# Two-layer streaming encoder: weight columns loaded in blocks, a convolution half merged, states loaded ahead

**Profile.** One profiled execution on the slowest core, in us unless ns is written; L12 is line 12 of the kernel. 1 busy time (PEld: TensorE's weight loads), 2 busy tenths in 40 slices (PEclk: granted clock), 3 DMA queues, 4 the chain that ended last, 5 costly groups with the idle time before them and its releaser, 6 DMA issues.

```text
span 2206.6 us, 23517 instructions; the slowest of 8 cores (2181.7 to 2206.6 us)
## 1 busy us (share of the span) xinstructions
PE 1134.2 (51%) x7285; PEld 696.0 (32%) x7285; DVE 1085.4 (49%) x2431; ACT 527.0 (24%) x979; POOL 236.7 (11%) x383
## 2 busy tenths in 40 slices
PE   0136555555556464656556555645454656544424
PEld 0024333333333242424333333324242424321312
DVE  1054555555554546454555555454655454552432
ACT  0022223232322222222223231222222222311211
POOL 1201010101010101001010101010101001010020
PEclk9966676767667556666666766667676767657656
DMA  9900000000000000000000000000000000001010
GB/s 171 158 7 4 3 18 0 20 1 20 1 20 0 20 1 19 1 19 1 10 11 0 20 1 20 1 19 1 20 1 20 1 20 1 11 7 43 4 45 24
DMA packets 20534, 42.02 MB, mean 19 GB/s; under 512 B 1775, under 2 KB 11247, under 8 KB 20411
## 3 DMA queue, kind: packets, MB, share of 16 engines
q0 software_dynamic: 5760, 15.75, 4.6%
q1 hardware_dynamic: 12267, 16.11, 2.3%
q10 hardware_dynamic: 2384, 8.65, 1.2%
HBM read 45.69 MB, written 10.56 MB: 25 GB/s over the span
## 4 chain that ended last, share of the span: by engine, by line
PE 42%; DVE 27%; issue 11%; ACT 10%; DMA 6%; POOL 3%; DVEq 1%; ACTq 0%; another core or an unknown queue 0%; POOLq 0%; SPq 0%
PE psb L555 21%; DVE t_yc L701 5%; PE psb L632 4%; DMA t_Wab<-wab 2%; PE psb L542 2%; ACT t_Pb L894 2%; DVE t_xT L548 2%; DVE t_xnA L531 2%; ACT t_xT L545 1%; DVE t_yc L561 1%; PE psb L906 1%; PE psb L1063 1%; PE psb L710 1%; POOL t_gt L566 1%; ACT t_junk L560 1%
## 5 line engine op out<-in xcount | busy, mean ns | idle before, releaser
L632 PE MATMUL psb<-t_xTA,t_Wab 128*128 128x128 bf16 (+1 forms) x1632 | 221.0, 242 | 0.0
L555 PE MATMUL psb<-t_Wic,t_xT 128*128 128x512 bf16 (+1 forms) x544 | 179.5, 448 | 25.6 <-DVE t_xT L548 21.7
L555 PE MATMUL psb<-t_Wab,t_xTA 128*128 128x512 bf16 (+3 forms) x544 | 168.3, 438 | 21.0 <-DVE t_xTA L548 18.3
L701 DVE SCALAR_TENSOR_TENSOR t_yc<-t_ub,t_par,t_yc 128x128 f32<-128x128 f32 (+1 forms) x612 | 168.4, 340 | 0.0
L542 PE MATMUL psb<-t_identb,t_xnA 128*128 128x128 bf16 (+1 forms) x136 | 29.4, 302 | 260.4 <-DVE t_xnA L531 260.4
L632 PEld LDWEIGHTS psb<-t_xTA,t_Wab 128*128 128x128 bf16 x1632 | 155.3, 109 | 14.4 <-issue 1.0
L710 PE MATMUL psb<-t_cst,t_yc 128*128 128x128 f32 (+1 forms) x204 | 64.1, 427 | 185.3 <-DVE t_yc L561 183.9
L542 PE MATMUL psb<-t_identb,t_b16a 128*128 128x128 bf16 (+1 forms) x544 | 75.3, 297 | 153.5 <-DVE t_b16a L980 114.3
L542 PEld LDWEIGHTS psb<-t_identb,t_b16a 128*128 128x128 bf16 (+1 forms) x544 | 57.1, 140 | 167.9 <-issue 167.9
L555 PE MATMUL psb<-t_Woc,t_xT 128*128 128x512 bf16 (+1 forms) x272 | 94.3, 523 | 25.5 <-DVE t_xT L548 23.1
L555 PE MATMUL psb<-t_Woab,t_xT 128*128 128x512 bf16 (+1 forms) x272 | 96.2, 532 | 21.9 <-ACT t_xT L545 19.8
(11 more groups left out here) (248 smaller groups left out, 2685.5 us busy)
## 6 DMA issues: line engine op xcount, KB each, us to landing
t_xt<-xp ACTq DMA_DIRECT2D x16, 512.0 KB, 3.4
yp<-t_xt SPq DMA_DIRECT2D x16, 512.0 KB, 2.6
t_Wab<-wab POOLq DMA_DIRECT2D x8, 834.0 KB, 32.7
t_Wic<-wic POOLq DMA_DIRECT2D x8, 512.0 KB, 19.2
t_Woab<-woab POOLq DMA_DIRECT2D x8, 256.0 KB, 26.0
t_Woc<-woc POOLq DMA_DIRECT2D x8, 256.0 KB, 10.3
t_Sm<-sb SPq DMA_DIRECT2D x8, 256.0 KB, 2.9
sbs<-t_Sm SPq DMA_DIRECT2D x4, 256.0 KB, 2.3
```

The source lines that it names most:

```text
L555: op("pe", lambda e, k=k: e.matmul(pb[0:NT, 0:ncols], lhsT=lhs[:, k, 0:NT], rhs=W[:, k, c0:c0 + ncols], start=(k == 0), stop=(k == 7)), re ...
L632: op("pe", lambda e, k=k, ch=ch, cc=cc, pb=pb: e.matmul(pb[:, cc * NT:(cc + 1) * NT], lhsT=Wab[:, k, CBQ + ch * 128:CBQ + (ch + 1) * 128], ...
L701: op("dve", lambda e, uv=uv, yv=yv, ch=ch, j=j: e.scalar_tensor_tensor(out=yv, in0=uv(j), scalar=cw[:, ch * 4 + j:ch * 4 + j + 1], in1=yv, ...
```

**Timings so far.**

| what | value |
|---|---|
| time, median of 3 runs | 2190.86 us (2188.02 to 2195.47) |
| the profiled execution: its own time / its span | 2208.23 us / 2206.6 us |
| spans of the 8 cores in it | 2181.7 to 2206.6 us |
| busy PE / VectorE (DVE) / ScalarE (ACT) / GpSimd (POOL) | 1134.2 / 1085.4 / 527.0 / 236.7 us |
| shares of the chain that ended last | PE 42%, DVE 27%, issue 11%, ACT 10%, DMA 6%, POOL 3% |
| PE idle before L710 (transposes of the convolution) | 185.3 us, of which 183.9 us ended by DVE L561 |
| a load of the state (Sm from sb), issue to landing, median | 2.9 us, 8 of them |
| a store of the state (Sm to sbs), issue to landing, median | 2.3 us, 4 of them |

**Computes.**

```python
def ab_layer(h, ...):
    z = rms_norm(h, norm_g) @ w_in            # w_in: 1024 x 3336, "Wab" in the kernel
    a_q, a_k, a_v, a_g, b_qkv, b_g, b_beta, b_alpha = split_cols(z, AB_WIDTHS)
    ...
    o_a = o_a.reshape(Bn, T, A_WIDTH) * jax.nn.silu(a_g)
    c, new_hist = causal_conv(b_qkv, conv_hist, conv_w)      # 4 taps, 1536 channels, SiLU
    bq, bk, bv = jnp.split(c, 3, axis=-1)
    ...
    o_b, s_new = gated_delta_rule(bq, bk, bv, beta, g, s0.astype(f32), chunk)
    o_b = rms_norm(o_b, o_norm).astype(h.dtype).reshape(Bn, T, B_WIDTH) * jax.nn.silu(b_g)
    y = h + jnp.concatenate([o_a, o_b], axis=-1) @ w_out
    return y, (new_k, new_v, s_new.astype(h.dtype), new_hist)

def pool_layer(h, ...):
    z = rms_norm(h, norm_g) @ w_in
    ...
    y = h + (mixed * jax.nn.silu(gate)) @ w_out
```

**Change tried.** Wab is loaded in six blocks of columns, eight DMAs each (48 in place of 8), and each projection waits for its own block alone. The record of stream C now begins before the second half of the convolution, so that this half is merged with A of the next tile; C has three PSUM banks and A two. In the sample tile the four states are loaded once, into four buffers (Sm and three that are free by then), right after the merge of X and Y, and are updated and stored from there; the second load of each state is gone.

```diff
--- before.py
+++ after.py
@@ -461,7 +461,15 @@
                 S.dma("pool", dst3[:, c, :], src[:, c * N:(c + 1) * N], writes=[wk])
             return keys
         WK = {}
-        WK[id(Wab)] = load_weight(wab, Wab, NAB, "Wab")
+        WKB = {}
+        for (c0_, n_) in ((CQ, 512), (CKV, 264), (CAG, 512), (CBG, 512), (CBQ, 768), (CBQ + 768, 768)):
+            ks = []
+            for c in range(8):
+                wk = "Wab_%d_%d" % (c0_, c)
+                ks.append(wk)
+                S.dma("pool", Wab[:, c, c0_:c0_ + n_], wab[:, c * NAB + c0_:c * NAB + c0_ + n_], writes=[wk])
+            WKB[c0_] = ks
+        WK[id(Wab)] = [k for ks in WKB.values() for k in ks]
         WK[id(Woab)] = load_weight(woab, Woab, 1024, "Woab")
         WK[id(Wic)] = load_weight(wic, Wic, 2048, "Wic")
         WK[id(Wgrp)] = load_weight(wgrp, Wgrp[:].rearrange("p a b n -> p (a b) n"), 256, "Wgrp")
@@ -553,7 +561,7 @@
             pb, pk = bank()
             for k in range(8):
                 op("pe", lambda e, k=k: e.matmul(pb[0:NT, 0:ncols], lhsT=lhs[:, k, 0:NT], rhs=W[:, k, c0:c0 + ncols], start=(k == 0), stop=(k == 7)),
-                   reads=[lhskey] + WK[id(W)], writes=[pk], acc=(k > 0))
+                   reads=[lhskey] + (WKB[c0] if (W is Wab and c0 in WKB) else WK[id(W)]), writes=[pk], acc=(k > 0))
             return pb, pk
 
         def silu2(dst, z, zkey, tmp, tmpkey, dstkey, NT, n):
@@ -630,7 +638,7 @@
                     ch = c4 * 4 + cc
                     for k in range(8):
                         op("pe", lambda e, k=k, ch=ch, cc=cc, pb=pb: e.matmul(pb[:, cc * NT:(cc + 1) * NT], lhsT=Wab[:, k, CBQ + ch * 128:CBQ + (ch + 1) * 128], rhs=xTA[:, k, 0:NT], start=(k == 0), stop=(k == 7)),
-                           reads=["xTA"] + WK[id(Wab)], writes=[pk], acc=not (k == 0 and cc == 0))
+                           reads=["xTA"] + WKB[CBQ if ch < 6 else CBQ + 768], writes=[pk], acc=not (k == 0 and cc == 0))
                 if sample:
                     op("act", lambda e, c4=c4, pb=pb: e.activation(out=ubS[:, c4 * 4:(c4 + 1) * 4, :, 3:19], in_=pb[:, 0:256].rearrange("p (c s l) -> p c s l", c=4, s=4), func=AF.Copy),
                        reads=[pk], writes=[ukey])
@@ -828,10 +836,14 @@
                 S.merge(recX, recY, recE)
             else:
                 S.merge(recX, recY)
+            if sample:
+                SS = ((Sm, "Sm"), (zq[:].rearrange("p (h d) -> p h d", h=4), "zq"), (zag[:].rearrange("p (h d) -> p h d", h=4), "zag"), (zbg[:].rearrange("p (h d) -> p h d", h=4), "zbg"))
+                for s_ in range(4):
+                    S.dma("sp", SS[s_][0][:] if s_ == 0 else SS[s_][0], sb[s_].rearrange("h k v -> k h v"), writes=[SS[s_][1]])
             op("dve", lambda e: e.scalar_tensor_tensor(out=cat[0:NT, 0:512], in0=oa[0:NT, :], scalar=0.5, in1=gA[0:NT, 0:512], op0=ALU.mult, op1=ALU.mult), reads=["oa", "gA"], writes=["b16a"])
-            bank_pool[0] = [0, 1, 2, 3, 4]
+            bank_pool[0] = [0, 1, 2]
+            recC = S.record()
             conv_half(1)
-            recC = S.record()
             for qi, (src, sk) in enumerate(((cq, "tc"), (ckk, "tc"))):
                 op("dve", lambda e, src=src: e.tensor_tensor(out=junk[0:NT, 0:512], in0=src[0:NT, :], in1=src[0:NT, :], op=ALU.mult), reads=[sk], writes=["junk"])
                 op("dve", lambda e, qi=qi: e.tensor_reduce(out=gt_[0:NT, 8 + qi * 4:12 + qi * 4], in_=junk[0:NT, 0:512].rearrange("p (h d) -> p h d", h=4), axis=AX.X, op=ALU.add), reads=["junk"], writes=["gtn"])
@@ -948,8 +960,9 @@
                 pws, pwsk = bank()
                 po1, po1k = bank()
                 for s_ in range(4):
-                    S.dma("sp", Sm[:], sb[s_].rearrange("h k v -> k h v"), writes=["Sm"])
-                    op("act", lambda e: e.activation(out=Sbf[:], in_=Sm[:], func=AF.Copy), reads=["Sm"], writes=["Sbf"])
+                    Ss_, Sk_ = SS[s_]
+                    Ssv = Ss_[:] if s_ == 0 else Ss_
+                    op("act", lambda e, Ssv=Ssv: e.activation(out=Sbf[:], in_=Ssv, func=AF.Copy), reads=[Sk_], writes=["Sbf"])
                     op("dve", lambda e, s_=s_: e.tensor_tensor(out=wTz[:], in0=pwv, in1=colmb[:, s_, :].unsqueeze(1).to_broadcast([128, 4, 64]), op=ALU.mult), reads=[pwk, "junk"], writes=["Pb0"])
                     op("pool", lambda e, s_=s_: e.tensor_tensor(out=qTz[:], in0=qTB[:, :, 0:64], in1=colmb[:, s_, :].unsqueeze(1).to_broadcast([128, 4, 64]), op=ALU.mult), reads=["qTa", "junk"], writes=["Pb0"])
                     for h in range(4):
@@ -964,10 +977,11 @@
                     pds, pdsk = bank()
                     for h in range(4):
                         op("pe", lambda e, pds=pds, h=h: e.matmul(pds[:, h * 128:(h + 1) * 128], lhsT=kdm[:, h * 128:(h + 1) * 128], rhs=vnew[0:64, h * 128:(h + 1) * 128], start=True, stop=True), reads=["Pb1", "Lb"], writes=[pdsk], acc=(h > 0))
-                    S.dma("sp", Sm[:], sb[s_].rearrange("h k v -> k h v"), writes=["Sm"])
-                    op("dve", lambda e, s_=s_: e.tensor_tensor(out=Sm[:], in0=Sm[:], in1=gtot_ap[:, 4 * s_:4 * s_ + 4].unsqueeze(2).to_broadcast([128, 4, 128]), op=ALU.mult), reads=["Sm", "gtot"], writes=["Sm"])
-                    op("dve", lambda e, pds=pds: e.tensor_tensor(out=Sm[:].rearrange("p h d -> p (h d)"), in0=Sm[:].rearrange("p h d -> p (h d)"), in1=pds[:, 0:512], op=ALU.add), reads=["Sm", pdsk], writes=["Sm"])
-                    S.dma("sp", sbs[s_].rearrange("h k v -> k h v"), Sm[:], reads=["Sm"], is_output=True)
+                    Ss_, Sk_ = SS[s_]
+                    Ssv = Ss_[:] if s_ == 0 else Ss_
+                    op("dve", lambda e, s_=s_, Ssv=Ssv: e.tensor_tensor(out=Ssv, in0=Ssv, in1=gtot_ap[:, 4 * s_:4 * s_ + 4].unsqueeze(2).to_broadcast([128, 4, 128]), op=ALU.mult), reads=[Sk_, "gtot"], writes=[Sk_])
+                    op("dve", lambda e, pds=pds, Ssv=Ssv: e.tensor_tensor(out=Ssv, in0=Ssv, in1=pds[:, 0:512].rearrange("p (h d) -> p h d", h=4), op=ALU.add), reads=[Sk_, pdsk], writes=[Sk_])
+                    S.dma("sp", sbs[s_].rearrange("h k v -> k h v"), Ssv, reads=[Sk_], is_output=True)
             po2, po2k = bank()
             for h in range(4):
                 op("pe", lambda e, h=h: e.matmul(po2[0:NT, h * 128:(h + 1) * 128], lhsT=qkT[0:NT, h * NT:(h + 1) * NT], rhs=vnew[0:NT, h * 128:(h + 1) * 128], start=True, stop=True), reads=["qkT", "Lb"], writes=[po2k], acc=(h > 0))
@@ -987,7 +1001,7 @@
 
             S.stop()
             if t + 1 < NTP:
-                bank_pool[0] = [5, 6, 7]
+                bank_pool[0] = [3, 4]
                 recA = S.record()
                 emit_A(t + 1)
                 S.stop()
```

**Effect.** Run time went down by 3.9%.

The changed kernel takes 2107.54 us (median of 10 runs, 2096.67 to 2112.47) against 2188.12 us for the kernel before measured beside it: ratio 0.9605, 95% interval 0.9577 to 0.9634, so 4% faster: 81 us by the medians, about 86 us by the ratio. The forecast was 2138 us.

What follows compares the result with a forecast made beforehand. The prediction took the second convolution half and the delta chain behind it as the path that sets the end. From 2190.9 us it took 30 us (merge) and 23 us (prefetched states): 2138 us, between 2090 and 2185.

Steps and rivals of the forecast that it cites:

- The input stage delays the delta chain: Steady prompt tiles: the next tile's input stage costs up to 10.8 us a tile, in 15 tiles.
- a net 2 us a tile: Prompt tiles: recording the convolution with the delta chain starts the input stage about 9 us earlier; net gain 30 us.
- The estimate of 4 us: Prompt tiles: the norm's two VectorE operations ahead of the SiLU product delay the delta chain's queries by about 4 us.
- the prediction's net: Prompt tiles: queries about 4 us later, L555 some 7 us earlier, put at 2 us a tile, -30 us.
- The load of x waits for the store of y: Prompt tiles: the next x loads into the buffer being stored, so not all of the earlier start is kept.
- Fewer PSUM banks cost little: Merged streams: fewer PSUM banks per stream should cost little, each being evicted within the chain; no size given.
- Prefetched states save 23 us: Sample tile: four prefetched buffers take state loads and stores out of a 38.5 us series, -23 us.
- The estimate of what remains: Sample tile: about 15 us of the 38.5 us stretch should remain with four prefetched buffers.
- The split of the weights brings nothing: Start, Wab load: the split brings about nothing; the extra issues are worth plus or minus 4 us.
- The strongest way to the other side: Prompt tiles: norm's wait for x stalls convolution 4 us beyond L555's gain, +60 against -23, 2228 us; slower overall 0.15.

**Why the prediction was right, and where its sizes were off.**

The kernel became 81 to 86 us faster where 53 us were forecast. The main cause is that the second half of the convolution is merged with the next tile's input stage (load of x, norm, projections): with this half alone put back ahead of the merge the kernel took 2173.84 us in place of 2107.54 us, so the merge is worth 66 us of the gain. The other two parts of the change together, the split of Wab and the prefetched states, are worth 15 us. The delta stage below is the stretch of a tile from the first half of `cat` to the second half; it holds the second convolution half and the delta rule.

1. *The input stage delays the delta chain by up to 10.8 us a tile, and starting it inside the convolution gives back a net 2 us a tile, 30 us.* The mechanism was right, and this is the term that was mis-sized: 4.4 us a tile, 66 us. By the prediction's own working the queries come 4 us later, so the gain behind them was put at 6 us. Measured in one tile of each, counted from the start of the delta stage, the changed kernel against the one with the half put back:
   - The gates (L851) start at 19.5 us against 15.6 us. That is the 4 us: the norm stands ahead of the SiLU product and makes VectorE wait 3.15 us for x.
   - The queries (L865) end at 22.8 us against 21.3 us, only 1.5 us later. Before, the norm's two operations stood between the gates and the queries and took 2.44 us beside three GpSimd products; inside the convolution GpSimd is idle and they take 0.88 us. The estimate of 4 us fits the gates and leaves this out.
   - The output sum (L988) starts at 48.8 us against 53.3 us, so 6.0 us are gained behind the queries, as the prediction's net implies. 1.8 us of them lie where it did not look: the input stage's last matmuls no longer stand between those of the second state update, and the stretch from the copy of the state to the output sum fell from 5.42 to 3.60 us.

   So in the sum the delay at the queries is what was too large. That the cheaper norm by itself shortens the stage is not shown: with the three products moved to VectorE in the kernel before, the queries ended 1.9 us earlier and the delta stage still took 59.2 us.

2. *The load of x waits for the store of y, so not all is kept.* Right, and it was the largest reserve: with a third x buffer (in a kernel for timing alone, whose group map reads other weights) the time was 2070.43 us, 37 us less, and the delta stage took 51.5 us. What then remains above the last prompt tile's 49 us, about 2.5 us a tile, was not taken apart.

3. *Fewer PSUM banks cost little.* Right: with the narrow pools (three and two banks) and no merge of the convolution the delta stage took 59 us, as before. What they cost inside the merge was not tried.

4. *Prefetched states save 23 us in the sample tile.* Right in kind: the stage fell from 70.7 to 52.3 us, 18.4 us. The estimate of what remains was low, 15 us where 20.3 us were measured. The stretch held seven loads and three stores on the chain, 28 us (the first of the eight loads had landed before it), and all of them went; but 10 us of masks, products and matmuls that had run beside them now stand on the chain, among them 7.6 us of GpSimd's masking products.

5. *The split of the weights brings nothing, within 4 us.* Right in kind: no projection starts earlier, because the first tile's norm stands behind all weight issues on GpSimd. But it costs more than the 4 us allowed: that norm comes 5 us later (100.65 us with whole rows, 105.52 us split, on one core each; the first tile's delta stage starts 7 us later at the median of the eight cores), and with whole rows the kernel took 2092.21 us. GpSimd's issue that waits for the last Wab transfer starts at 62.37 us split and at 55.48 us with whole rows, so the same bytes landed later. The Trainium skill, "DMA: Bandwidth & Descriptors", section "Bandwidth", advises batching a DMA to 1 MiB or more; the direction agrees here, where each of the eight DMAs of 834 KB became six of 66 to 192 KB (counted as written to SBUF), but these runs do not tell the size of a transfer from the number of issues.

6. *The strongest way to the other side: the norm stalls the convolution by 4 us more than the earlier projections give back.* The stall is there (3.15 us), but the delta stage still fell by 5.5 us on average.

A part was given back in the stages that follow, 9 us in all between the two cores compared. Nearly all of it lies in the output projection, from the second half of `cat` to the end of its additions: summed over 15 tiles it took 138.7 us before, 147.3 us after and 139.0 us with the convolution half put back, while the rest of these stages took 730.5 and 730.8 us. So the merge causes it. The matmuls of the output projection became longer with the same shapes and counts (groups of core 1, first before, then after):

```profile
L555 PE MATMUL psb<-t_Woab,t_xT 128*128 128x512 bf16 (+1 forms) x272 | 90.3, 506 | 21.9 <-ACT t_xT L545 19.8 <-ACT t_junk L560 2.1
```

```profile
L563 PE MATMUL psb<-t_Woab,t_xT 128*128 128x512 bf16 (+1 forms) x272 | 99.7, 547 | 21.9 <-ACT t_xT L553 19.8 <-ACT t_junk L568 2.1
```

The mean granted clock of these stretches was 0.66 before, 0.61 after and 0.66 with the half put back (0.5 is the level of 1.2 GHz, 1 that of 2.4 GHz). In the 7 us from 12 to 5 us ahead of them TensorE had been busy for 5.5 us before and with the half put back, and for 3.3 us after, when the input stage was nearly through. That the lower clock is the way by which the merge lengthens them is read from these rows and was not tried by itself.

**What to carry to other kernels.**

When two streams are merged, work that stands between two merges runs alone; drawing it into a merge lets the other stream fill the engines it leaves idle, and the gain is read at both ends, where the other stream's work starts and where its last pieces disappear. An operation drawn ahead also brings its wait to the head of an in-order queue, so its input must be there earlier too: here one more buffer was worth 37 us. Splitting a load can help where the consumer waits for that load; here it waited for the queue that issues it, and the split cost some 7 us.

**What the runs showed of the hardware.**

VectorE and GpSimd slow each other when both work on large tensors in SBUF. A 128x512 scale from f32 to bf16 on VectorE took 0.47 us with GpSimd idle and a median of 1.26 us beside GpSimd's tensor products; a 128x512 product of two SBUF tensors took 0.68 and 1.52 us. GpSimd's product vbb took 1.03 us with VectorE idle (kernel after) and 1.21 us beside it (kernel before). With the three products moved to VectorE, no scale of the input norm took over 0.49 us. The Trainium skill, "SBUF — State Buffer", section "SBUF: two separate sides", describes a pair of ports that the two engines share, which one holds for a whole instruction while the other stands still; the trace agrees, as VectorE's operations grew by about 0.8 us while GpSimd's products of 1.2 to 1.3 us ran one after another. Whether one waits for the whole of the other or both only run slower, no run here tells apart.
